# A decoder layer on eight cores: a fourth place for high parts in the tail, one split moved, and the down loads of the first feed-forward reordered

## The diff under test

Three edits:

1. `HIGH_SLOTS` goes from 3 to 4. The fourth place is at `raw_at`, over dead tiles of the mixing stage. So `split_high(n)` waits for the use of unit n - 4 instead of n - 3, and for n = 3 for the mixing stage's last readers of that space. `y_out` moves to the space of `w_dec` and `w_aaa`.
2. The split of the first gate unit (n = 18) moves from before `down 4` to behind `turn_hid 5`, that is before `down 5`, on ScalarE and VectorE alike.
3. In SyncE's queue the x parts 2 and 3 move behind `load_down(2)` and `load_down(3)`.

```diff
-    RING, HIGH_SLOTS = 6, 3
+    RING, HIGH_SLOTS = 6, 4
...
-            split = [("split", n + 1)] if n + 1 < len(SPLIT_TAIL) - 1 else []
+            late = n + 1 == len(SPLIT_TAIL) - 2
+            split = [("split", n + 1)] if n + 1 < len(SPLIT_TAIL) - 1 and not late else []
...
         ahead.append(step)
+        if step == ("turn_hid", NG - 1):
+            ahead.append(("split", len(SPLIT_TAIL) - 2))
         if step == ("turn", "ple"):
             ahead.append(("split", len(SPLIT_TAIL) - 1))
...
-        y_out, mixed = after_raw.take("y_out", [P, KD, C]), after_raw.take("mixed", [P, KR, C])
+        y_out = nc.alloc_sbuf_tensor_at("y_out", [P, KD, C], F32, offset=w_dec_at)
+        mixed = after_raw.take("mixed", [P, KR, C])
...
-        high_places = [wH_at, wH_at + slot_size, aH_at]
+        high_places = [wH_at, wH_at + slot_size, aH_at, raw_at]
...
             store_hidden(GROUPS - 1)
-            load_x_again(2)
-            load_x_again(3)
             for i in range(2, len(DOWNS)):
                 load_down(i)
+                if i in (2, 3):
+                    load_x_again(i)
                 if 2 <= i < 6:
                     load_group(i + 2)
...
-                    if n == HIGH_SLOTS - 1:
+                    if n == 2:
                         unit_used(act, 0)
+                    if n == 3:
+                        act.wait_ge(m["y_fin"], 3)
+                        for q in range(2):
+                            act.wait_ge(full((("ple", q), 0)), nth((("ple", q), 0)))
```

More of the change, by code:

```diff
@@ L486, in build @@
         raw_places = [aH_at, hT_at, aL_at, aH_at + slot_size, hT_at + slot_size, aL_at + slot_size, wH_at + 2 * slot_size]
-        high_places = [wH_at, wH_at + slot_size, aH_at]
+        high_places = [wH_at, wH_at + slot_size, aH_at, raw_at]
         assert len(raw_places) == RING + 1 and len(high_places) == HIGH_SLOTS and wH_at + 3 * slot_size <= raw_at
+        assert raw_at + slot_size <= rs_at
         slots, lows = ([nc.alloc_sbuf_tensor_at(f"{n}{i}", [P, KD * NB], dt, offset=at) for i, at in enumerate(raw_places)]
```

## What the kernel has to compute

```python
h = x + 0.5 * swiglu(rms_norm(h, norm_ffn1), ffn1_w1, ffn1_w3, ffn1_w2)   # first feed-forward
z = rms_norm(h, norm_mix) @ w_in
y = concat(rwkv7_group(z[..., :RWKV_COLS], ...), chunked_sgu_group(z[..., RWKV_COLS:], ...))
h = h + y @ w_out
h = h + 0.5 * swiglu(rms_norm(h, norm_ffn2), ffn2_w1, ffn2_w3, ffn2_w2)   # second feed-forward
gate = sigmoid(rms_norm(h, norm_ple) @ w_ple_gate)
h = h + gate * (p @ w_ple)
out = rms_norm(h, norm_final)
```

## The kernel as it stood

| | |
|---|---|
| runs of the kernel before | 1194.99, 1195.44, 1195.80 us |
| the profiled execution | 1194.87 us, its span on the slowest core (core 4) 1193.0 us |
| spans of the eight cores | 1174.9 to 1193.0 us |
| TensorE busy | 1127.1 us (94% of the span) |
| VectorE, ScalarE, GpSimd busy | 769.9, 410.7, 111.7 us |
| HBM read, written | 116.59 MB, 15.20 MB |

### One profiled run, no edit

One profiled execution on the slowest core, in us unless ns is written; L12 is line 12 of the kernel. 1 busy time (PEld: TensorE's weight loads), 2 busy tenths in 40 slices (PEclk: granted clock), 3 DMA queues, 4 the chain that ended last, 5 costly groups with the idle time before them and its releaser, 6 DMA issues. The chain is left out here.

```text
span 1193.0 us, 16154 instructions; the slowest of 8 cores (1174.9 to 1193.0 us)
## 1 busy us (share of the span) xinstructions
PE 1127.1 (94%) x6460; PEld 923.3 (77%) x6460; DVE 769.9 (65%) x970; ACT 410.7 (34%) x513; POOL 111.7 (9%) x100
## 2 busy tenths in 40 slices
PE   3979999999999998899999999999889999999996
PEld 1768888888888887688888887667689899867875
DVE  5788878787878775334142454448779933659886
ACT  5543222321323123121020432533532225247673
POOL 0000000000000000000000234333432100110001
PEclk9989999999999999899999999999999859999998
DMA  7013221224222217722321220100035423699990
GB/s 215 15 54 87 90 88 54 101 77 141 73 70 88 89 71 212 212 106 66 107 91 45 88 75 26 53 18 1 36 85 183 107 63 70 176 336 320 317 330 20
DMA packets 71596, 132.84 MB, mean 111 GB/s; under 512 B 29017, under 2 KB 35161, under 8 KB 68834
## 3 DMA queue, kind: packets, MB, share of 16 engines
q1 hardware_dynamic: 68896, 124.14, 33.6%
q10 hardware_dynamic: 2626, 7.67, 2.0%
HBM read 116.59 MB, written 15.20 MB: 110 GB/s over the span
## 5 line engine op out<-in xcount | busy, mean ns | idle before, releaser
L1152 PE MATMUL psum<-b_high,up_high 128*128 128x512 f32 x616 | 243.3, 395 | 29.6 <-DVE b_low L2163 19.4
L1153 PE MATMUL psum<-b_low,up_high 128*128 128x512 f32 x616 | 241.7, 392 | 0.0
L1154 PE MATMUL psum<-b_high,up_low 128*128 128x512 f32 x616 | 241.6, 392 | 0.0
L1152 PEld LDWEIGHTS psum<-b_high,up_high 128*128 128x128 f32 x616 | 116.7, 190 | 57.8 <-issue 26.3
L1152 PE MATMUL psum<-unit_high,down_high 128*128 128x512 f32 x352 | 138.9, 395 | 8.7 <-DVE down_low L2258 8.7
L1709 ACT ACTIVATE up_high<-up_full 128x1024 fp32r<-128x1024 f32 (+1 forms) x66 | 76.7, 1194 | 185.2 <-DVE up_full L2202 162.0
L1154 PE MATMUL psum<-unit_high,down_low 128*128 128x512 f32 x352 | 138.6, 394 | 0.0
L1153 PE MATMUL psum<-unit_low,down_high 128*128 128x512 f32 x352 | 138.4, 393 | 0.0
L1154 PEld LDWEIGHTS psum<-b_high,up_low 128*128 128x128 f32 x616 | 116.9, 190 | 24.6
L1153 PEld LDWEIGHTS psum<-b_low,up_high 128*128 128x128 f32 x616 | 117.0, 190 | 24.0
L2208 DVE TENSOR_TENSOR up_low<-up_full,up_high 128x1024 fp32r<-128x1024 f32 (+1 forms) x66 | 90.6, 1397 | 3.3 <-ACT up_high L1709 1.0
(11 more groups left out here) (319 smaller groups left out, 1796.1 us busy)
## 6 DMA issues: line engine op xcount, KB each, us to landing
slot<-in_ffn_w SPq DMA_DIRECT2D x15, 2048.0 KB, 19.1
up_full<-in_ffn_up SPq DMA_DIRECT2D x44, 512.0 KB, 3.8
unit_full<-hid_scr SPq DMA_DIRECT2D x11, 1024.0 KB, 6.7
hid_scr<-stage SPq DMA_DIRECT2D x10, 1024.0 KB, 4.1
down_full<-in_ffn_w SPq DMA_DIRECT2D x16, 512.0 KB, 3.7
raw<-in_w_in SPq DMA_DIRECT2D x9, 512.0 KB, 3.8
raw<-in_w_in ACTq DMA_DIRECT2D x9, 512.0 KB, 3.9
hT<-in_xT SPq DMA_DIRECT2D x4, 1024.0 KB, 12.1
```

The costliest lines, as they stand in the source:

```text
L1152: pe.matmul(acc, weights_high, high, start=first, stop=False)
L1153: pe.matmul(acc, weights_high, low, start=False, stop=False)
L1154: return pe.matmul(acc, weights_low, high, start=False, stop=last)
```

## A guess before measuring

TensorE was taken as the bound in both feed-forwards, the slowest core setting the time. Core 4: 1193.0 - 8.45 + 3.65 + 0.5 = 1188.7, plus 1.87 and 0.57, gives 1191.1 us; range 1184 to 1197.

## Measured

Run time stayed within half a per cent, down by 0.48%.

The changed kernel takes 1190.0 us (median of 20 runs), the kernel before 1195.5 in the same session: a ratio of 0.9952, 95% interval 0.9928 to 0.9975. The forecast was 1191 us. The profiled execution of the changed kernel took 1188.9 us, 1.8 more than the span of its slowest core.

A forecast was written before the change was run, and what follows sets the result against it.

The forecast's parts named there:

- the sum: All terms added per core; slowest was core 4: 1193.0 - 8.45 + 3.65 + 0.5 = 1188.7 us of span.
- The stall and the low clock behind it: Third down step, first feed-forward, core 4: 5.60 us of TensorE waiting plus 2.85 at low clock, all taken as gain.
- 4 us of cover: Third down step: the load's low part was forecast ready 1.7 to 4.6 us before TensorE wants it.
- cores 4, 2 and 6 are the ones that count: Whole kernel: these cores end within 2 us of each other, so a gain counts only as far as all get it.
- D: End of the second feed-forward: start of ScalarE's `downH` copy, 1165.96 on core 4, from which later times are counted.
- the list of signs: What would show the forecast right or wrong, including the tail's two additions starting over 7 us behind `downH`.
- the low clock cost: Gate 0 after the longer TensorE wait: between 0 and 1.35 us, taken as 0.5.
- The 0.9 and 0.4 us on cores 6 and 2: Tail: gains given to these cores from high parts starting earlier with the fourth place; nothing on core 4.
- The stall did not stay in part: Rival at the third down step: load still late, half the loss stays, 1195.3 us; chance 0.10.
- The gates did begin at the low level: Rival at gate 0: 1.2 GHz throughout, 3.4 us more than taken, 1194.5 us; chance 0.08.
- The gate split was not free: Rival in the tail: the moved low part finds cover and costs nothing, 1186.9 us or lower; chance 0.09.
- The mixing stage drew the same clocks: Rival in the mixing stage: no core draws the long low stretch, some 8 to 9 lower, about 1182 us; chance 0.12.

The follow-up runs named there:

- e1_down_order: The kernel before with only x parts 2 and 3 moved behind the third and fourth down loads: 1189.6 us, ratio 0.9954.
- e9_less_busy_before_gates: The changed kernel with 15 identity matmuls added on TensorE ahead of the turn of the residual: 1189.3 us, ratio 0.9940.
- e2_gate_split: The kernel before with only the first gate unit's split moved behind the last turned hidden tile: 1196.8 us, ratio 1.0018.
- e3_fourth_place: The kernel before with only the fourth high place, moved `y_out` and the two waits for n = 3: 1195.4 us, ratio 1.000.
- e4_no_gate_move: The changed kernel with the move of the first gate unit's split undone: 1193.7 us, ratio 0.9977.
- e8_busy_in_mixing: `e5_halves_apart` with 28 identity matmuls added ahead of three sparse steps of the mixing stage: 1176.2 us, ratio 0.9840 to the kernel before.
- e5_halves_apart: The changed kernel with the first gate unit's high part back in place and VectorE's low part halved around `downL`: 1187.6 us, ratio 0.9927.
- e10_half_busy_in_mixing: `e5_halves_apart` with 14 identity matmuls added ahead of three sparse steps of the mixing stage: 1182.4 us, ratio 0.9890 to the kernel before.

## Looking back

### Why the prediction was right, and where it wasn't

The time and the sign held, and so did the mechanisms of edits 2 and 3; the sizes that were carried into the sum did not all hold. By its own steps:

**Edit 3.** The stall and the low clock behind it are gone, with 4 us of cover against 1.7 to 4.6 predicted, and landing within 5 us of the issue on core 4 (4.4; 4.2 to 6.9 over all). As a local price 8.45 is right: 19.33 became 10.88. As a gain in time it was too large: `e1_down_order` gave 5.5 us. The first product of cores 2 and 4 ended 12 us earlier, where the prediction named 8; the edit explains 8.4 of it, the rest is a difference between executions. The step that failed is the choice to carry core 4's stall, the worst of all eight, into the slowest core's sum. The mean loss was 16.3 - 10.9 = 5.4 us, and which core is slowest is mostly set later. What was measured, 5.5, is the mean over cores. The first step of this choice was the reading that cores 4, 2 and 6 are the ones that count.

**Edit 2.** The order and the wait are as worked out: additions end at D + 7.98, where 8.3 was predicted, and core 4 lost 3.34, not 3.65. The low part ended at D + 6.7, not D + 6.9, and the additions start there, not "over 7 us behind" as the list of signs had it. Against the row of core 4 the sum was nearly right: the stretch behind `down 4` grew from 27.38 to 31.66, by 4.28, where 4.15 was predicted. Of this 3.33 lie before the end of the additions, 0.93 between them and gate 0 and 1.53 in gate 0; 1.54 of wait before gate 1 went. So the low clock cost 0.9 on core 4 (0.8 on average by `e9_less_busy_before_gates`), not 0.5. But core 4 had the least to lose: averaged over the cores the edit costs about 1.7 (0.7 to 2.8 by the pair of profiles), since cores that had waited up to 4.5 us for `downL` got that back. `e2_gate_split` moved the time by 2.1 us (-0.2 to +4.5), which holds this mean. The same choice as in edit 3 was made here, with the opposite sign: a gain taken 3 us too large and a cost taken some 2.5 us too large. That the sum of 4.3 came near the measured 5.7 (3.0 to 8.6) is in part the luck of these two.

**Edit 1.** Nothing, as forecast: `e3_fourth_place` at 1.000. The 0.9 and 0.4 us on cores 6 and 2 are below what the runs tell; mean tails in single profiles differ by 0.8 us one way (before to `e3_fourth_place`) and 1.6 the other (`e1_down_order` to `e4_no_gate_move`), so its local effect stays open.

**The rivals.** The stall did not stay in part. The gates did begin at the low level, but only the first eight matmuls ran at it: gate 0 took 7.3 on core 4, not the 10.8 of that rival. The gate split was not free on core 4 by the traces, though the time of `e1_down_order` can't tell it from free. The mixing stage drew the same clocks as before on the slowest core, 0.85 in the window of the earlier trace rows; that rival names the largest single cause of the spread between cores, and `e8_busy_in_mixing` shows what it is worth to the slowest core when it is taken away, about 10 us against `e5_halves_apart` (two intervals that just touch), where 8 to 9 were estimated from two windows.

**What I took for a property of a core was a draw.** I treated cores 4, 2 and 6 as the slow ones. In the profile of the kernel after they are 4 and 3, in `e2_gate_split` 6 and 2, in `e5_halves_apart` 7 and 6; and over 18 timed runs of the kernel after each of the eight cores is the slowest at least once. The three repeats that agreed within 0.8 us were few: 20 runs of the kernel before go from 1191.4 to 1206.8. The mean of all eight spans in the profiles is 1184.0 before and 1180.0 after; the span of the slowest is the largest of eight such draws.

### What to carry to other kernels

When eight cores run the same program and the slowest sets the time, look at the edited place on all of them and carry the mean (and the spread), unless the same core is slowest in several profiles. Before moving a blocking split, try cutting it in half around what waits for it: the half that fits under existing work costs nothing there (the stretch behind `down 4` was 28.0 us, and 29.8 or more in every profile with the undivided one). And look for stretches where TensorE is "busy" at a low granted clock; filling them was worth about 10 us beside the other edits and 7.4 alone, where the change studied here gave 5.7.

### What the hardware did that was not expected

**A third clock level, on pairs of cores.** In four profiled executions two neighbouring cores held a granted clock of 0.81 from about the start of the second feed-forward on, for 122 to 135 us in all: cores 4 and 5 in `e4_no_gate_move`, 0 and 1 in `e8_busy_in_mixing`, 2 and 3 in `e2_gate_split` and in `e10_half_busy_in_mixing`. The stretch from the mixing stage to the end of `down 4` takes 103.0 to 104.4 us on those cores, where the others take 91 to 97, so some 10 us more. The prediction knew only 1.00 and 0.50. The Trainium skill, page "TensorE: Matmul & The Clock Gate", Part 1 (on the clock gate), tells of a peak-current limit of 13/16 of the clock that takes a whole die once three of its cores run dense matmuls. 13/16 is the 0.81 of these rows; that a whole die goes down is not what they show, as core 6 in the rows of `e4_no_gate_move` is at 0.96 beside cores 4 and 5, though all eight cores run the same products. A timed run of the same kernel does show it: 1326.6 us, with cores 0 to 3 at a mean clock of 0.814 to 0.822 and cores 4 to 7 at 0.980 to 0.988. What decides between none, a pair and a die is open; no run here was made for it.

**A busy engine at the low level.** In the kernel after core 4 was 96% busy in the window of 860 to 1000 us (134.91 of 140), much of it with products of 32 and 64 rows and columns, and stayed at the low level for 41 us. The small products alone don't make it: core 5 runs the same ones, and its low stretch there lasted 10.2 us. 28 full-size matmuls, 7.0 us in all, cut the sum of the low stretches of the stage to 3 to 10 us on every core; 14 left 10 to 24.

**A small load behind three large ones.** 512 KB took 5.3, 7.7 and 12.2 us on average (14.5 at most) with one, two and three transfers of 1 MB ahead in the queue: 2.4 us for the second and 4.5 for the third.
